# Hybrid decoder step on 8 cores: the few extra tokens laid out by heads in four partition groups

### Which function is being tuned?

```python
def retention_chunk(state, q, k, v, log_gamma):
    L = q.shape[1]
    n = jnp.arange(L, dtype=jnp.float32)
    diff = n[:, None] - n[None, :]
    decay = jnp.where(diff >= 0, jnp.exp(log_gamma[:, None, None] * jnp.maximum(diff, 0.0)), 0.0)
    qf, kf, vf = q.astype(jnp.float32), k.astype(jnp.float32), v.astype(jnp.float32)
    scores = jnp.einsum('blhd,bmhd->bhlm', qf, kf) * decay[None]
    inner = jnp.einsum('bhlm,bmhe->blhe', scores, vf)
    q_dec = qf * jnp.exp((n + 1.0)[:, None] * log_gamma[None, :])[None, :, :, None]
    cross = jnp.einsum('blhd,bhde->blhe', q_dec, state)
    k_dec = kf * jnp.exp((L - 1.0 - n)[:, None] * log_gamma[None, :])[None, :, :, None]
    new_state = jnp.exp(L * log_gamma)[None, :, None, None] * state + jnp.einsum('blhd,blhe->bhde', k_dec, vf)
    return new_state, inner + cross
```

### What was edited?

The extra tokens' keys, values and retention outputs move from one 32-row tile with four heads side by side (32 x 512) to a tile of 128 rows by 128, where partition group h holds head h. Values are also kept block-diagonal (128 x 512), so one product serves four heads. The sums of partials of k and v are plain float32 products into the four partition groups; that of kv keeps its two parts. The scores of the extra tokens' keys go to one bank instead of two. In ORDER1 the sum of kv comes after the k product of OWN; in ORDER2 the cache transposes ("dt") are spread in twos, and one output block comes earlier. The gain of slot 5 moves from GpSimd to VectorE, the extra tokens' rows have their own tile for the statistics, and tables are laid out to match. The diff, cut:

```diff
          ("stat", FEW), ("gain", 6), ("prep", 6), ("split", "k", 0), ("split", "k", 1), ("stat", OWN), ("z", "kv", OWN),
-         ("diag",), ("sum", "kv"), ("stat", 6), ("z", "kv", 6), ("part", "k"), ("out", "k"), ("z", "k", OWN), ("rsb",),
+         ("diag",), ("stat", 6), ("z", "kv", 6), ("part", "k"), ("z", "k", OWN), ("sum", "kv"), ("out", "k"), ("rsb",),
          ("turn", "kv", OWN), ("z", "k", 6), ("sum", "k"), ("z", "cq", "a"), ("turn", "kv", FEW), ("z", "q", "a"),
-         ("cqs",), ("cqn",), ("z", "q", "b"), ("nope", 0), ("nope", 1),
+         ("cqs",), ("cqn",), ("z", "q", "b"), ("turn", "kv", 6), ("nope", 0), ("nope", 1),
          ("qpe", OWN), ("qpe", FEW), ("qlat", 0), ("qlat", 1), ("qlat", 2), ("qlat", 3), ("turnp", OWN), ("turnp", FEW),
-         ("split", "v", 0), ("split", "v", 1), ("turn", "kv", 6), ("turn", "k", OWN), ("z", "g", "a"), ("part", "v"), ("out", "v"), ("z", "v", OWN),
+         ("split", "v", 0), ("split", "v", 1), ("turn", "k", OWN), ("z", "g", "a"), ("part", "v"), ("out", "v"), ("z", "v", OWN),
          ("z", "g", "b"), ("silu",), ("sum", "v"), ("gain", 5), ("prep", 5), ("z", "v", 6), ("stat", 5),
           ("turn", "k", FEW)]
-    o += [("z", "kv", 5), ("gain", 4), ("prep", 4), ("stat", 4), ("z", "k", 5), ("state", FEW), ("state", 6), ("gain", 3),
+    o += [("z", "kv", 5), ("gain", 4), ("prep", 4), ("stat", 4), ("z", "k", 5), ("state", 6), ("state", FEW), ("gain", 3),
           ("turn", "kv", 5), ("prep", 3), ("stat", 3), ("z", "v", 5), ("gain", 2),
...
-                        pool.tensor_tensor(vd_few[:], k.v_few[:], k.decay[0:R, FEW, :].unsqueeze(2).to_broadcast([R, H, DK]),
-                                           ALU.mult).then_inc(S["vd_few"], 1)
+                        pool.wait_ge(S["rope_out"], ROPE["z", "k", FEW] + 1)
+                        pool.tensor_tensor(kd_few[:], k.k_few[:], k.decay_few[:, 0:1].to_broadcast([P, DK]), ALU.mult)
+                        pool.tensor_tensor(k.v_few[:], k.few_rows[:].unsqueeze(1).to_broadcast([P, H, DK]),
+                                           k.decay_few[:, 3:3 + H].unsqueeze(2).to_broadcast([P, H, DK]), ALU.mult
+                                           ).then_inc(S["vd_few"], 1)
                 elif s[0] == "gather":
...
+                    if j == FEW:
+
+                        for h in range(1, H):
+                            dve.reciprocal(rs[h * R:(h + 1) * R, j:j + 1], sd[0:R, j:j + 1])
                     dve.reciprocal(rs[0:n, j:j + 1], sd[0:n, j:j + 1]).then_inc(S["x_rs"], 1)
                     dve.wait_ge(S["x_rs"], i + 1)
...
                     pe.wait_ge(S["sel_r"], 1)
-                    pe.matmul(zbank(s)[0:R, 0:WIDTH[g]], sel_r[:], few_hi[:, 0:WIDTH[g]], start=True, stop=False)
-                    pe.matmul(zbank(s)[0:R, 0:WIDTH[g]], sel_r[:], few_lo[:, 0:WIDTH[g]], start=False, stop=True
-                              ).then_inc(S["z_ready"], 1)
+                    if g == "kv":
+                        pe.matmul(zbank(s)[0:R, 0:LAT], sel_r[:], few_hi[:, 0:LAT], start=True, stop=False)
+                        pe.matmul(zbank(s)[0:R, 0:LAT], sel_r[:], few_lo[:, 0:LAT], start=False, stop=True
+                                  ).then_inc(S["z_ready"], 1)
+                    else:
+
+                        for h in range(H):
+                            m = pe.matmul(zbank(s)[h * R:(h + 1) * R, 0:DK], sel[:], few_z[:, h * DK:(h + 1) * DK], start=True,
+                                          stop=True, skip_group_check=True, tile_position=(0, h * R))
+                        m.then_inc(S["z_ready"], 1)
                 elif s[0] == "turn":
                     wait_turn_bank(s)
                     pe.wait_ge(S["ident_in"], 16)
-                    n = rows(s[2])
+                    n = z_rows(s[1], s[2])
                     for b, src in enumerate(turned_from(s)):
...
                     pe.wait_ge(S["q_out"], 2)
-                    for b in range(2):
-                        h = 2 * s[1] + b
-                        pe.matmul(bank[0:R, RE_BANK[s[1]], b * Q:(b + 1) * Q], k.krT[:, h, P:Q], k.qrT[:, h, :],
-                                  start=True, stop=True)
+                    for h in range(H):
+                        pe.matmul(bank[h * R:(h + 1) * R, RE_BANK, 0:Q], k.krT[:, h, P:Q], k.qrT[:, h, :], start=True, stop=True,
+                                  skip_group_check=True, tile_position=(0, h * R))
                 elif s[0] == "state":
                     j, i = s[1], STATE[s]
...
                         pe.wait_ge(S["v_out"], VJOB["z", "v", j] + 1)
-                    n = rows(j)
+                    if j == FEW:
+                        pe.matmul(bank[:, 7, :], kd_few[:], k.v_few[:].rearrange("p h d -> p (h d)"), start=False, stop=False,
+                                  skip_group_check=True).then_inc(S["state_done"], 1)
+                        continue
                     for h in range(H):
-                        keys = k.k_few[:, h, :] if j == FEW else ra[:, ROPE["z", "k", j] % 2, h * DK:(h + 1) * DK]
-                        vals = vd_few[:, h, :] if j == FEW else vd[:, h, :]
-                        m = pe.matmul(bank[:, 7, h * DK:(h + 1) * DK], keys, vals, start=i == 0 and h == 0,
+                        keys = ra[:, ROPE["z", "k", j] % 2, h * DK:(h + 1) * DK]
+                        m = pe.matmul(bank[:, 7, h * DK:(h + 1) * DK], keys, vd[:, h, :], start=i == 0 and h == 0,
                                       stop=i == len(STATE) - 1 and h == H - 1, skip_group_check=True)
                     m.then_inc(S["state_done"], 1)
...
         return [("av", ct, i) for i in tiles]
 
-    o = [("inner",), ("inner_few", 0), ("inner_few", 1)] + av(0, 0, 1, 2, 3, 4) + [("ro", 0)] + av(0, 5) + [("ro", 1)]
-    o += av(0, 6) + [("roe", 0)] + av(0, 7) + [("roe", 1)] + av(0, 8) + [("rss",)] + av(1, 0) + [("rsp", 0)] + av(1, 1)
-    o += [("rsp", 1), ("new",)] + dt(0, 1, 2, 3) + [("rt", OWN)] + av(1, 2) + dt(4, 5)
-    o += [("rt", FEW)] + dt(6) + av(1, 3) + dt(7, 8, 9) + av(1, 4) + dt(10, 11) + [("ds", 0), ("ds", 1)] + av(1, 5, 6, 7)
-    o += [("mx",)] + av(1, 8) + [("mrow",), ("wo", 0), ("wo", 1), ("wo", 2), ("lsum",), ("wo", 3), ("pdt", 0), ("pdt", 1), ("wo", 4),
-                                 ("dav",), ("wo", 5), ("ot",), ("wo", 6), ("uv", 0), ("uv", 1), ("wo", 7)]
+    o = [("inner",), ("inner_few",)] + av(0, 0, 1, 2, 3, 4) + [("ro", 0)] + av(0, 5) + [("ro", 1)]
+    o += av(0, 6) + [("roe", 1)] + av(0, 7, 8) + [("rss",)] + av(1, 0) + [("rsp", 0)] + av(1, 1)
+    o += [("rsp", 1), ("new",)] + dt(0, 1) + av(1, 2) + dt(2, 3) + [("rt", OWN)] + dt(4) + av(1, 3) + dt(5)
+    o += [("rt", FEW)] + dt(6, 7) + [("ds", 0)] + dt(8, 9) + av(1, 4) + dt(10, 11) + av(1, 5) + [("ds", 1)] + av(1, 6, 7)
+    o += [("wo", 0), ("mx",)] + av(1, 8) + [("mrow",), ("wo", 1), ("wo", 2), ("lsum",), ("wo", 3), ("pdt", 0), ("pdt", 1),
+                                            ("wo", 4), ("dav",), ("wo", 5), ("ot",), ("wo", 6), ("uv", 0), ("uv", 1), ("wo", 7)]
     return o
 
...
@@ -1386,52 +1423,48 @@
         def wait_ring(s):
             if BEFORE2[s]:
                 wait_emptied(pe, BEFORE2[s])
-            elif BANK2[s] == RE_BANK[1]:
-                pe.wait_ge(S["inner_few_out"], 2)
 
         for s in ORDER2:
             if s in TURN2:
                 wait_ring(s)
                 out = rbank(s)
             if s[0] == "rss":
+
                 pe.wait_ge(S["k_last"], 3)
-                pe.wait_ge(S["inner_few_out"], 2)
-                for h in range(H):
-                    m = pe.matmul(out[:, h * DK:(h + 1) * DK], k_sample[:, h, :], k.v_few[:, h, :], start=True, stop=True)
-                m.then_inc(S["ring"], 1)
+                pe.matmul(out, k_sample[:], k.v_few[:].rearrange("p h d -> p (h d)"), start=True, stop=True
+                          ).then_inc(S["ring"], 1)
             elif s[0] == "rsp":
+                pe.wait_ge(S["k_last"], 3)
                 for h in range(2 * s[1], 2 * s[1] + 2):
-                    o = bank[:, 7, h * DK:(h + 1) * DK]
-                    pe.matmul(o, k_last[:, h, :], k.v_own[:, h, :], start=True, stop=False)
-                    m = pe.matmul(o, k_halo[:, h, :], k.v_few[:, h, :], start=False, stop=True)
+                    pe.matmul(bank[:, 7, h * DK:(h + 1) * DK], k_last[:, h, :], k.v_own[:, h, :], start=h == 0, stop=False,
+                              skip_group_check=True)
                 if s[1] == 1:
-                    m.then_inc(S["rsp"], 1)
+                    pe.matmul(bank[:, 7, :], k_halo[:], k.v_few[:].rearrange("p h d -> p (h d)"), start=False, stop=True,
+                              skip_group_check=True).then_inc(S["rsp"], 1)
             elif s[0] == "ro":
                 pe.wait_ge(S["inner_out"], 1)
-                pe.wait_ge(S["inner_few_out"], 2)
+                pe.wait_ge(S["inner_few_out"], 1)
                 for h in range(2 * s[1], 2 * s[1] + 2):
```

(100 more changed lines are left out.)

103 lines of the change are left out of this document (51 added, 52 removed).

### Where does the old version spend its time?

How to read it: one execution, slowest core, us unless ns; L and a number is a source line. 1 busy time by engine, 2 the same in 40 slices (tenths; PEclk the granted TensorE clock), 3 DMA queues, 4 the chain that set the end, 5 groups by cost and what they waited for, 6 DMA issues and landing times. The chain is left out here.

```text
span 405.0 us, 7259 instructions; the slowest of 8 cores (400.7 to 405.0 us)
## 1 busy us (share of the span) xinstructions
PE 379.7 (94%) x2625; PEld 332.2 (82%) x2625; DVE 161.9 (40%) x394; ACT 118.3 (29%) x249; POOL 45.6 (11%) x65
## 2 busy tenths in 40 slices
PE   0779999999999999999999999999999999999993
PEld 0558987878889889898865673799999999999993
DVE  2573354223533475454521243014555664530002
ACT  3661017053532461211212021311443333231110
POOL 0102221022541301010340000000000000000001
PEclk9999999999999999999999579999999999999998
DMA  7999772332613000001649201689887885646911
GB/s 182 330 241 283 271 257 109 98 127 76 223 53 106 2 22 0 2 0 36 259 150 311 106 28 30 247 256 328 277 306 290 269 322 195 250 163 189 342 52 53
DMA packets 11842, 69.25 MB, mean 171 GB/s; under 512 B 2496, under 2 KB 3552, under 8 KB 8096
## 3 DMA queue, kind: packets, MB, share of 16 engines
q1 hardware_dynamic: 11520, 66.17, 48.7%
q0 software_dynamic: 288, 2.62, 1.7%
HBM read 67.42 MB, written 1.36 MB: 170 GB/s over the span
## 5 line engine op out<-in xcount | busy, mean ns | idle before, releaser
L96 PE MATMUL banks<-s_w_hi,s_x_hi 128*128 128x512 f32 x128 | 50.7, 396 | 2.5 <-DVE s_kp_ab L714 2.5
L98 PE MATMUL banks<-s_w_hi,s_x_lo 128*128 128x512 f32 x128 | 50.0, 391 | 0.0
L97 PE MATMUL banks<-s_w_lo,s_x_hi 128*128 128x512 f32 x128 | 49.9, 390 | 0.0
L1708 DVE SCALAR_TENSOR_TENSOR s_conv<-s_uT,s_taps,s_conv 128x134 f32<-128x134 f32 x88 | 27.7, 356 | 27.4 <-ACT s_conv L1649 25.1
L1777 PE MATMUL banks<-s_hn,s_wide 128*128 128x134 f32 x320 | 37.0, 277 | 0.0
L1777 PEld LDWEIGHTS banks<-s_hn,s_wide 128*128 128x128 f32 x320 | 36.8, 189 | 0.0
L96 PEld LDWEIGHTS banks<-s_w_hi,s_x_hi 128*128 128x128 f32 x128 | 24.0, 188 | 8.8 <-issue 4.2
L1649 ACT ACTIVATE s_conv<-s_uT,s_taps 128x134 f32<-128x134 f32 x44 | 19.5, 491 | 31.5 <-DVE s_uT L1698 31.5
L98 PEld LDWEIGHTS banks<-s_w_hi,s_x_lo 128*128 128x128 f32 x128 | 24.0, 188 | 5.2
L97 PEld LDWEIGHTS banks<-s_w_lo,s_x_hi 128*128 128x128 f32 x128 | 24.1, 188 | 4.6
L1777 PE MATMUL banks<-s_hn,s_raw 128*128 128x134 f32 x192 | 22.3, 277 | 0.0
(11 more groups left out here) (290 smaller groups left out, 655.4 us busy)
## 6 DMA issues: line engine op xcount, KB each, us to landing
s_wide<-in_w_up SPq DMA_DIRECT2D x5, 2048.0 KB, 11.6
s_raw<-in_w_up SPq DMA_DIRECT2D x4, 2048.0 KB, 9.1
s_wide<-in_w_down SPq DMA_DIRECT2D x3, 1408.0 KB, 10.1
s_raw<-in_w_down SPq DMA_DIRECT2D x3, 1408.0 KB, 7.6
s_xr<-in_xr SPq DMA_DIRECT2D x8, 512.0 KB, 4.4
s_w_out<-in_w_out SPq DMA_DIRECT2D x2, 2048.0 KB, 15.1
s_w_out<-in_w_up SPq DMA_DIRECT2D x2, 2048.0 KB, 8.6
s_xt<-in_xT SPq DMA_DIRECT2D x7, 512.0 KB, 4.2
```

The lines of the kernel that those rows point to most:

```text
L96: pe.matmul(out, hi_x, hi_w, start=first, stop=False)
L97: pe.matmul(out, hi_x, lo_w, start=False, stop=False)
L98: return pe.matmul(out, lo_x, hi_w, start=False, stop=last)
L1708: m = dve.scalar_tensor_tensor(out=conv[:, i % 2, b, :], in0=uT[:, i, b, t:t + CW], scalar=taps[:, i, b, t:t + 1], in1=conv[:, i % 2, b, : ...
```

### What were the times without the change?

| what | before |
|---|---|
| median of 3 runs (range) | 407.87 us (404.67 to 422.41) |
| profiled execution: time, span of its slowest core | 406.56 us, 405.0 us |
| span of core 2 (profiled); median core of each die | 405.0 us; 401.7 us, 401.7 us |
| TensorE (PE) busy | 379.7 us, 94% |
| PE weight load busy | 332.2 us, 82% |
| VectorE, ScalarE, GpSimd busy | 40%, 29%, 11% |
| granted clock of core 2, 215 to 230 and 230 to 245 us | 0.81, 0.74 |
| the same of the other seven cores | 1.00, 1.00 |

### What was expected?

TensorE, busy 94% of the span with an in-order queue, was taken to bound the kernel. Savings summed to 8.6 us, from the profiled 406.6 to 398 us, range 393 to 404.

### What happened to the run time?

Faster: a run takes 2.8% less time than it did.

The changed kernel takes 395.19 us (median of 4 runs, 395.01 to 395.97), the kernel before 407.55 us beside it (median of 4). The ratio is 0.972, with a 95% interval of 0.967 to 0.978: faster by 2.8%. In the profiled executions the time went from 406.56 to 395.97 us, the slowest core's span from 405.0 to 394.4 us, the mean span of the eight cores from 402.0 to 391.7 us. In most executions of the experiments some cores held a lower granted clock for long stretches, so the experiments are compared by the lengths of stages in which the clock stood at 1.00, and by whole times only where that is said.

The account below looks back on a forecast made before the run.

Parts of the forecast that it names:

- the likeliest case: Whole kernel: faster by over 2%, chance 0.57, against 0.39 for within 2% and 0.04 for slower.
- The main mechanism: Whole kernel: TensorE, busy 94% of the span with an in-order queue, sets the end; time removed comes off nearly one for one.
- The sum of 8.6 us: Whole kernel: all savings added together, taking the profiled 406.6 us to 398 us.
- Block-diagonal values: Retention part: four 0.41 us products become one 512-column product of about 0.9, saving 0.7 us, about as much for new state.
- Column groups for the sample and halo outputs: Retention part: eight of twelve serial products go into four column groups, four become one; 3.5 to about 1.2 us, saving 2.3.
- The four small score products: Scores of the extra tokens' keys: 1.3 us falls to about 0.5, saving 0.8 us.
- The sums of partials of k and v: Sums of k and v: dropping the two-part form, with sixteen passes in groups, saves 0.7 us.
- Single transposes and a single meta-state product: Transposes and meta-state products: one in place of several gives perhaps 0.9 us.
- The bank order: k product: the new order should remove its 2.5 us wait for the bank that the rotation empties.
- Dealing out the cache transposes: Cache transposes: spreading them out changes only order, with no saving counted.
- Core 2's clock: Core 2's granted clock of 0.81 and 0.74, 215 to 245 us, makes the slowest core 3 us late; may come back.

Follow-up runs that it names:

- the first experiments: The changed kernel with the old bank order put back, 397.0 us, and with the old list of stage 2 put back, 393.9 and 395.6 us.

### Why was the prediction right, and where it was off?

The forecast was 398 us (393 to 404) and faster by over 2% as the likeliest case; measured were 395.2 us and a ratio of 0.972 (0.967 to 0.978). The main mechanism was right: TensorE's queue bounds the kernel, and what leaves it comes off the end. The up products of stage 3 took 88.2 us before and after, and the last stretch stayed too. The sum of 8.6 us was too small: the mean span of the eight cores fell by 10.3 us, 0.7 of it core 2's clock. Several of its terms were off, in both directions, and partly made up for each other.

The main cause of the measured gain is the form of the extra tokens' retention products in stage 2, which fell from 56.0 to 50.8 us, over half of the 9.9 us that the stretches gave on a core with an undisturbed clock. Its largest single part is their height. With zero rows alone in the kernel before, and with the same number, width and order of products, stage 2 took 52.35 us, 3.65 us less. With the changed kernel's eight sample and halo output products sent to one column group it took 52.1 us instead of 50.8. The rest of the forms, fewer products of the outputs and one transpose instead of four among them, was not tried alone.

- **Block-diagonal values, forecast 0.7 us for the retention outputs of the core's own tokens and as much for the new state.** This step was off in size, and the reason it gave was not the one at work. It saw a 32-row product at 0.41 us among full-height neighbours at 0.22 us, but looked for the gain in putting one 0.86 us wide product in place of four. The next product after it is dear as well (0.42 us), and so is an attention product behind such a group (1.05 us instead of 0.86). The outputs fell by 1.17 us (3.81 to 2.64 us), the new state's products by 1.2 us (2.94 to 1.75). Padding with zeros alone, with no block-diagonal values, brought them to the same 2.64 us and to 1.78. The Trainium skill says in "TensorEngine Tiling (Array Packing)", under Key Properties, that changing the tiling mode drains TensorE. The trace fits that: about 0.4 us for each round trip from 128 rows to 32 and back (three starts 0.32, 0.42 and 0.32 us apart instead of 0.22 each).
- **Column groups for the sample and halo outputs, forecast 2.3 us.** They fell from 3.5 to 0.99 us, by 2.6. In one group the eight products took 1.87 us, in four 0.57. The Trainium skill's "TensorE: Matmul & The Clock Gate", Part 3, has products on different tiles of the array run side by side, and these numbers agree.
- **The four small score products, forecast 0.8 us.** They fell from 1.3 to 0.5 us.
- **The sums of partials of k and v, forecast 0.7 us.** This step failed in its direction: they cost 0.1 us more each. The 0.9 us for the first parts, and as much for the second, were lengths that overlap; from start to start the sums took 0.47 and 0.54 us and now take 0.35 and 0.36, but the products ahead of and behind each became dearer by 0.2 to 0.3 us together. The forecast priced them without their neighbours.
- **Single transposes and a single meta-state product, forecast 0.9 us.** Read on core 3, about 1 us went: four transposes of the extra keys at 0.43 us became one that starts 0.02 us ahead of its successor, four of the extra retention outputs at 0.43 us became one of 0.11, and the state products of slot 6 and of the meta tokens together went from 2.1 to 1.75 us. None was tried alone.
- **The bank order, forecast 2.5 us by removing a wait.** The size held: with the old order put back, the cq product of the mean core started 2.4 us later. The wait was moved, though, not removed. The k product of the own tile starts at once, and the k product of slot 6 now waits until the kv result of slot 6 has been rotated: 3.6 us on core 7, 2.3 on core 4, 1.9 on core 2, 1.7 on core 0, 1.3 on core 1, 0.7 on core 5, 0.2 on core 6, none of 0.3 us or more on core 3. VectorE on core 7 had been idle for 3.36 us for the statistics of slot 6. The old wait was 2.5 to 4.0 us on the eight cores, and on seven of them (all but core 2, from which the forecast took its 2.5) it was followed by split products 0.43 us apart instead of 0.23, so it cost more than its length. That the forecast of 2.5 us came so close is partly luck: a dearer wait went, and a shorter one came. On core 7 of the changed kernel such a wait, with such products behind it, is still there, and it is the slowest core.
- **Dealing out the cache transposes "changes only order".** Not so. With the old list of stage 2 put back, stage 2 took 50.2 to 50.3 us instead of 50.8. The new order costs 0.6 us, mostly a new 1.0 us wait for the exponentials.
- **Not in the sum at all: the gain of slot 5 on VectorE.** With it put back on GpSimd, a wait of 1.07 us returned and the middle of stage 1 grew by 1.3 us. The product had waited 1.0 us for the low part of x before.
- **Core 2's clock.** The forecast left open whether a core would again lose clock in stage 2. None did in the profile after, nor in the six profiles of the experiments, two of which were of the kernel before with padded rows. Core 2 had lost 5.6 us by it, and had started 2 us ahead of the mean core, so the slowest core of before stood 3 us above the median core. That a particular form of work prevents the loss was not shown. Part of the fall between the two profiled executions (406.56 to 395.97 us) is therefore luck. Of the executions of the kernel before that were timed beside the first experiments, the two with no core below a mean clock of 0.98 took 404.1 and 404.6 us. Against those the changed kernel would be some 9 us faster, an estimate, as it was not timed beside them.

Against the kernel before, then: about 2.2 us at the start (bank order, with the half-speed products behind the wait); 2.5 us in the rest of stage 1 (1.3 of it the moved gain, 0.8 the scores, and 0.4 that no run takes apart, among it the transposes of slot 6's kv result, moved out of this stretch, and the fewer transposes and state products of the extra tokens); and 5.2 us in stage 2 (3.65 height, 1.3 column groups, less 0.6 for the order). The 0.9 that is left over in stage 2 belongs to the other forms, a remainder and not a measurement. About 0.6 of it can be read in the chain of waits: the twelve sample and halo products took 2.88 us with zero rows, and the nine of the changed kernel, with eight of them in one group, 2.29.

### What carries over to other kernels?

Price a small product by the distance between starts, of itself and of both its neighbours, and not by its own length: a product over 32 rows in a run of 128-row ones made three starts late, and the sums of partials, which became shorter by 0.1 to 0.2 us, made their neighbours dearer by more. Zero rows up to full height cost no TensorE time that these traces show (stage 2 fell by 3.65 us), but clearing them took VectorE time, and in one place it lengthened stage 1 by 1.3 us; they can be tried before any new layout. Column groups paid where outputs are 32 rows high (1.87 to 0.57 us). When a list is reordered to free a bank, look for the next product that reuses one, on the core where its data come latest, and count what each moved piece had been covering.

### What did the hardware show beyond expectation?

A run of 32-row products is not dear in itself: the eight passes of the sample state's four products started 0.11 us apart at 32 rows, and at full height 0.11 as well. The price lies in the change of height. With the sample and halo outputs, which fill 32 columns of the array, zero rows took the six products of a pair of heads from 1.77 to 1.44 us.

A wait can cost more than its length. On the kernel after, core 2 waited 1.93 us before the k product of slot 6, and the split products that followed from 35.23 us on were 0.43 us apart, at a granted clock of 0.50, which is the lower of the two levels (1.2 GHz), against 0.23 at 2.4 GHz; core 7 did the same after 3.58 us. Core 0, after 1.70 us, went on at 0.23. The length of the wait alone does not decide it: core 2 of the kernel before waited 2.50 us and went on at 0.23 as well. The timeline of core 7 of the changed kernel, at a granted clock of 0.51 from 35.8 to 39.2 us:

```profile
35.77 0.70 PE L101 MATMUL banks<-s_w_hi,s_x_hi 128*128 128x512 f32 x1 [3.58 <-DVE s_kp_ab L733]
36.26 0.63 PE L102 MATMUL banks<-s_w_lo,s_x_hi 128*128 128x512 f32 x1
36.69 0.63 PE L103 MATMUL banks<-s_w_hi,s_x_lo 128*128 128x512 f32 x1
37.12 0.63 PE L101 MATMUL banks<-s_w_hi,s_x_hi 128*128 128x512 f32 x1
```
